# A mixture-of-experts encoder layer: router on the unnormalised rows, two gathers ahead of the experts, token lists from a DRAM table, and the first-layer bias in 4 products per expert

**Profiler page.** How to read it: one execution, slowest core, us unless ns; L and a number is a source line. 1 busy time by engine, 2 the same in 40 slices (tenths; PEclk the granted TensorE clock), 3 DMA queues, 4 the chain that set the end, 5 groups by cost and what they waited for, 6 DMA issues and landing times.

```text
span 1522.9 us, 17962 instructions
## 1 busy us (share of the span) xinstructions
PE 1477.1 (97%) x7082; PEld 1045.4 (69%) x7083; DVE 1233.5 (81%) x1117; ACT 1040.1 (68%) x833; POOL 197.3 (13%) x79
## 2 busy tenths in 40 slices
PE   7999999968999999999999999999999999999995
PEld 6877776455667777777767777777777777777763
DVE  5868855256989988888888888888888888888883
ACT  5645441134877777777777777777777777777773
POOL 0000000001122211111111111111112111111111
PEclk9999999968999999999999999999999999999998
DMA  5221043138999999999999999999999999999982
GB/s 206 83 83 56 28 165 136 52 148 339 354 359 365 370 373 373 364 374 376 376 369 375 372 367 370 376 371 372 375 355 380 370 377 369 369 372 376 372 296 77
DMA packets 92182, 458.48 MB, mean 301 GB/s; under 512 B 8896, under 2 KB 9024, under 8 KB 59264
## 3 DMA queue, kind: packets, MB, share of 16 engines
q1 hardware_dynamic: 82592, 428.24, 73.0%
q0 software_dynamic: 7168, 25.17, 7.5%
q10 hardware_dynamic: 2336, 3.90, 0.7%
HBM read 440.11 MB, written 19.27 MB: 302 GB/s over the span
## 4 chain that ended last, share of the span: by engine, by line
PE 92%; DVE 3%; DMA 2%; issue 1%; ACT 1%; POOL 0%; SPq 0%; POOLq 0%; DVEq 0%; ACTq 0%
PE ps L1515 15%; PE ps L1517 15%; PE ps L1520 15%; PE ps L1529 8%; PE ps L1531 8%; PE ps L1534 8%; PE ps L1270 6%; PE ps L1435 4%; PE ps L1285 3%; DMA HT<-h_rows,place_idx 2%; PE ps L1502 1%; PE ps L1543 1%; PE ps L1508 1%; PE ps L1495 1%; PE ps L1345 1%
## 5 line engine op out<-in xcount | busy, mean ns | idle before, releaser
L1101 DVE TENSOR_TENSOR w_lo<-ring,w_hi 128x2048 fp32r<-128x2048 f32 x384 | 869.8, 2285 | 130.5 <-PE ps L1520 82.8
L663 ACT ACTIVATE w_hi<-ring 128x2048 fp32r<-128x2048 f32 x384 | 732.1, 1916 | 207.6 <-PE ps L1520 180.8
L1515 PE MATMUL ps<-w_hi,ht_hi 128*96 128x512 f32 x1024 | 285.2, 400 | 5.3 <-issue 5.3
L1517 PE MATMUL ps<-w_hi,ht_lo 128*96 128x512 f32 x1024 | 279.3, 395 | 0.0
L1520 PE MATMUL ps<-w_lo,ht_hi 128*96 128x512 f32 x1024 | 277.7, 393 | 0.0
L1517 PEld LDWEIGHTS ps<-w_hi,ht_lo 128*96 128x96 f32 x1024 | 166.7, 163 | 71.5
L1520 PEld LDWEIGHTS ps<-w_lo,ht_hi 128*96 128x96 f32 x1024 | 165.8, 162 | 70.9
L1515 PEld LDWEIGHTS ps<-w_hi,ht_hi 128*96 128x96 f32 x1024 | 159.1, 163 | 63.8 <-issue 6.0
L444 POOL DMA_INDIRECT sums<-HT,place_row x32 | 65.5, 2048 | 933.0 <-ACT HT L699 899.9
L437 POOL DMA_INDIRECT HT<-h_rows,place_idx x32 | 128.6, 4020 | 116.3 <-DVE place_row L1073 107.4
L1529 PE MATMUL ps<-w_hi,act_hi 128*96 128x512 f32 x496 | 137.7, 399 | 0.0
(11 more groups left out here) (241 smaller groups left out, 1313.5 us busy)
## 6 DMA issues: line engine op xcount, KB each, us to landing
ring<-in_w SPq DMA_DIRECT2D x384, 1024.0 KB, 7.1
ring<-in_w_in SPq DMA_DIRECT2D x13, 1024.0 KB, 5.1
ring<-in_w_out SPq DMA_DIRECT2D x2, 2048.0 KB, 11.6
X<-in_x SPq DMA_DIRECT2D x4, 512.0 KB, 6.9
h_rows<-HT ACTq DMA_DIRECT2D x4, 512.0 KB, 2.6
sums<-X SPq DMA_DIRECT2D x4, 512.0 KB, 7.9
out<-sums SPq DMA_DIRECT2D x4, 512.0 KB, 5.8
ring<-in_w_in SPq DMA_DIRECT2D x4, 256.0 KB, 6.1
```

The source lines that it names most:

```text
L663: nc.scalar.activation(w_hi[g % HIGHS][:, :], slot_of(g), ACT.Copy).then_inc(whi_ready, 1)
L1101: TT(w_lo[g % LOWS][:, :], slot_of(g), w_hi[g % HIGHS][:, :].bitcast(f32), ALU.subtract).then_inc(wlo_ready, 1)
L1515: MM(ps[0:CAP, c, :], a_hi, hi[:, c * W:(c + 1) * W], start=k == 0, stop=False)
L1517: MM(ps[0:CAP, c, :], a_lo, hi[:, c * W:(c + 1) * W], start=False, stop=False)
```

**Old kernel.**

| what | value |
|---|---|
| median of 3 runs | 1524.33 us (1522.04 to 1524.95) |
| profiled execution, its time | 1524.72 us |
| profiled execution, its span | 1522.9 us |
| TensorE busy (PE) | 1477.1 us, 97% |
| weight loads (PEld) | 1045.4 us, 69% |
| VectorE busy (DVE) | 1233.5 us, 81% |
| ScalarE busy (ACT) | 1040.1 us, 68% |
| GpSimd busy (POOL) | 197.3 us, 13% |
| mean granted TensorE clock | 0.984 |
| chain that ended last | PE 92%, DVE 3%, DMA 2%, issue 1%, ACT 1% |
| DMA over the span | 458.48 MB, mean 301 GB/s |

**Task.**

```python
def moe_ffn(h, w_router, b_router, w1, b1, w2, b2):
    """Top-4-of-32 routed clamped-SwiGLU experts"""
...
    logits = (ht @ w_router + b_router).astype(jnp.float32)
    top_val, top_idx = lax.top_k(logits, TOP_K)
    gates = jax.nn.softmax(top_val, axis=-1)
...
        u = xb @ w1[e] + b1[e]
        glu = jnp.minimum(u[:, :D_FF], SWIGLU_LIMIT)
        lin = jnp.clip(u[:, D_FF:], -SWIGLU_LIMIT, SWIGLU_LIMIT)
        act = glu * jax.nn.sigmoid(SWIGLU_ALPHA * glu) * (lin + 1.0)
        return act @ w2[e] + b2[e]
...
    y = y_blocks.reshape(P, D).astype(jnp.float32) * gate_buf[:, None]
    out = jax.ops.segment_sum(y, tok_buf, num_segments=T + 1)[:T]
...
def reference(x, positions, norm1_w, w_in, ret_log_decay_fwd, ret_log_decay_bwd, ret_norm_w,
              q_norm_w, k_norm_w, lambda_q1, lambda_k1, lambda_q2, lambda_k2, diff_norm_w,
              w_out, norm2_w, w_router, b_router, w1, b1, w2, b2):
...
        h = rms_norm(x, norm1_w[l])
        proj = h @ w_in[l]
        rq, rk, rv, rg, dq, dk, dv = jnp.split(proj, split_points, axis=-1)
        y_ret = retention_group(...)
        y_diff = diff_attention_group(...)
        mixed = jnp.concatenate([y_ret, y_diff], axis=-1)
        x = x + (mixed @ w_out[l]).astype(x.dtype)
        h2 = rms_norm(x, norm2_w[l])
        x = x + moe_ffn(h2, w_router[l], b_router[l], w1[l], b1[l], w2[l], b2[l])
```

**Patch.** The router multiplies transposed blocks of X, before the norm, by router weights into which the norm's weight was multiplied; the row's factor 1/rms is applied to the logits. Transposes go in halves, the first half of the last block ahead of its last output projection. The one-hot masks are built block by block, and the first two slabs are split before the last block's residual. The gathers of experts 0 and 1 are both issued at the start, into two buffers. One-hot products give the lists of experts 0 to 3 alone; for the others each token writes its number and gate into a zeroed DRAM table (16 indirect DMAs of 128 entries of 8 bytes, in passes 0 and 1), and one DMA reads the table in pass 2. The bias block now holds, for 16 experts, 16 high and 16 low rows in each 32-row group, so that 4 products per expert add both; a second block holds the other 16 experts. The diff, cut to its core:

```diff
--- before.py
+++ after.py
...
+            pool.wait_ge(proj_done, 4 * len(GROUPS))
+            nc.gpsimd.memset(zeros[:, :], 0.0).then_inc(filled, 1)
+            pool.wait_ge(filled, 4)
+            pool.dma_start(table.rearrange("(p r) v -> p (r v)", p=P), zeros[:, :]).then_inc(list_zeroed, 16)
+            pool.wait_ge(list_zeroed, 16)
...
+                nc.gpsimd.indirect_dma_start(to, None, h2_rows, bass.IndirectOffsetOnAxis(ap=idx, axis=0)).then_inc(landed, 16)
...
+            def enter(j):
+
+                nc.gpsimd.indirect_dma_start(table, bass.IndirectOffsetOnAxis(ap=entry_at[:, j:j + 1], axis=0),
+                                             entry[:, j // NB, j % NB, :], None).then_inc(entries_in, 16)
+
+            for b in range(NB):
+                pool.wait_ge(h2_stored[b], 16)
+            pool.wait_ge(idx_ready, 1)
+            fetch(hrow, place_idx[0:CAP, 0:1], row_in)
+            pool.wait_ge(idx_ready, 2)
+            fetch(yrows, place_idx[0:CAP, 1:2], second_in)
             for p in range(NE + 2):
+                if p == 1:
+                    for j in range(8, 16):
+                        enter(j)
                 if p == 2:
                     pool.wait_ge(sums_begun, 16 * (NB + 1))
                 if p >= 2:
-                    put(p - 2, (p - 2) % PLACES)
-                if p + 1 < NE:
-                    pool.wait_ge(hrT_done, p + 1)
-                    fetch(p + 1)
+                    n = p - 2
+                    put(n, place_row[0:CAP, n:n + 1] if n < EARLY else list_row[0:CAP, n:n + 1])
+                n = p + 2
+                if n < NE:
+                    pool.wait_ge(hrT_done, n if p else 1)
+                    if n < EARLY:
+                        pool.wait_ge(idx_ready, n + 1)
+                    if n == EARLY:
+                        pool.wait_ge(list_ready, 2)
+                    fetch(hrow, place_idx[0:CAP, n:n + 1] if n < EARLY else list_idx[0:CAP, n:n + 1], row_in)
+                if p == 0:
+                    pool.wait_ge(entry_ready, 3)
+                    for j in range(8):
+                        enter(j)
 
             def over_pass(n, e, at):
...
+            def XT_out(b, s):
+
+                act.wait_ge(XT_done, 2 * b + s + 1)
+                if b >= 2:
+                    act.wait_ge(lg_done, b - 1)
+                nc.scalar.activation(XT[:, b % 2, s * W:(s + 1) * W], bank(4 + 2 * (b % 2) + s), ACT.Copy).then_inc(XT_ready, 1)
+
+            for b in range(NB):
+                if b >= 1:
+                    XT_out(b - 1, 0)
+                    XT_out(b - 1, 1)
+                if b == NB - 1:
+                    XT_out(b, 0)
+                act.wait_ge(res_ready, 2 * (b + 1))
+                nc.scalar.activation(sqs, X[:, b, :], ACT.Square, accum_out=ssx[:, NB + b:NB + b + 1]).then_inc(sq_x, 1)
+                if b == NB - 1:
+                    XT_out(b, 1)
+                act.wait_ge(sq_x, NB + b + 1)
+                act.wait_ge(ms_x, NB + b + 1)
+                nc.scalar.activation(msx[:, NB + b:NB + b + 1], msx[:, NB + b:NB + b + 1], ACT.Sqrt).then_inc(sd_x, 1)
+                act.wait_ge(h2_ready, b + 1)
+                act.dma_start(h2_v[b], h2[:, b, :]).then_inc(h2_stored[b], 16)
+                if b == 0:
+                    w_high(0, 0)
+                if b == 1:
+                    act.wait_ge(b2_in, 48)
+                    nc.scalar.activation(b2_st[0:3 * NE, :], b2_sb, ACT.Copy).then_inc(b2hi_ready, 1)
+                    w_high(1, 1)
...
+                if n == EARLY:
+                    act.wait_ge(list_in, 16)
+                scale = gate_at[0:CAP, n:n + 1] if n < EARLY else listed[0:CAP, n, 1:2]
+                nc.scalar.activation(yrows, ps[0:CAP, at:at + 2, :], ACT.Copy, scale=scale).then_inc(y_ready, 1)
 
...
+                    if p == 2 and s == 0:
+                        act.wait_ge(entries_in, 16 * TOPK * NB)
+                        act.dma_start(listed[0:CAP].rearrange("p (c e) v -> p c (e v)", c=MAX_CHUNK),
+                                      table.rearrange("(c p e) v -> p c (e v)", c=MAX_CHUNK, p=CAP)).then_inc(list_in, 16)
...
+                STT(logits[:, b, :], bank(2 + b % 2, 0, NE), rsx[:, NB + b:NB + b + 1], pcols("brt"), ALU.mult, ALU.add
+                    ).then_inc(lg_ready, 1)
                 v.wait_ge(lg_ready, b + 1)
                 link(nc.vector.max(top8[:, b, :], logits[:, b, :]))
                 link(nc.vector.max_index(idx8[:, b, :], top8[:, b, :], logits[:, b, :]))
-
+                link(nc.vector.tensor_copy(topf[:, b, 0:TOPK], idx8[:, b, 0:TOPK]))
+                cols = slice(b * NE, (b + 1) * NE)
+                link(TT(chose[:, :, cols], iota_s[:, 0:NE].unsqueeze(1).to_broadcast([P, TOPK, NE]),
+                        spread(topf[:, b, 0:TOPK], NE), ALU.is_equal))
+                link(TT(gated[:, 0:2, cols], chose[:, 0:2, cols], chose[:, 2:4, cols], ALU.add))
+                TT(mask[:, b, :], gated[:, 0, cols], gated[:, 1, cols], ALU.add).then_inc(mask_ready, 1)
+
...
+            v.wait_ge(wr_in, 16)
+            TT(wr_sb, wr_sb, spread(pcols("n2w"), NE), ALU.mult).then_inc(wr_ready, 1)
             for b in range(NB):
+                if b == 2:
+                    choose(0)
+                    v.wait_ge(b2hi_ready, 1)
+                    TT(b2_st[2 * NE:3 * NE, :], b2_sb[2 * NE:3 * NE, :], b2_st[2 * NE:3 * NE, :].bitcast(f32), ALU.subtract
+                       ).then_inc(b2lo_ready, 1)
+                if b == 3:
+                    choose(1)
+                    v.wait_ge(b2lo_ready, 1)
+                    w_low(0)
+                    w_low(1)
                 for s in range(2):
                     w = 2 * b + s
                     v.wait_ge(op_done, w + 1)
                     cell = X[:, b, s * W:(s + 1) * W]
                     TT(cell, bank(w if w < 4 else w % 2), cell, ALU.add).then_inc(res_ready, 1)
+                if b == 3:
+                    choose(2)
                 norm_x(b, NB + b)
                 h2_out(b)
-            v.wait_ge(b2hi_ready, 1)
-            TT(b2_st[2 * NE:3 * NE, :], b2_sb[2 * NE:3 * NE, :], b2_st[2 * NE:3 * NE, :].bitcast(f32), ALU.subtract
-               ).then_inc(b2lo_ready, 1)
-            choose(0)
-            choose(1)
-            choose(2)
             choose(3)
...
+            def entries():
+
+                ranks = gated[:, :, :].rearrange("p k (b e) -> p k b e", b=NB)
+                link(TT(ranks, chose[:, :, :].rearrange("p k (b e) -> p k b e", b=NB),
+                        rank.unsqueeze(1).to_broadcast([P, TOPK, NB, NE]), ALU.mult))
+                spot, place = (logits.rearrange("p b e -> p (b e)")[:, TOPK * NB * i:TOPK * NB * (i + 1)] for i in range(2))
+                link(nc.vector.reduce_sum(spot, ranks.rearrange("p k b e -> p (k b) e"), AX.X))
+                link(TS(place, spot, -1.0, float(NE), ALU.add, ALU.mult))
+                TT(entry_at[:, :].rearrange("p (k b) -> p k b", k=TOPK), place.rearrange("p (k b) -> p k b", k=TOPK),
+                   topf[:, :, 0:TOPK].rearrange("p b k -> p k b"), ALU.add).then_inc(entry_ready, 1)
+                nc.vector.tensor_copy(entry[:, :, :, 0], tokens[:, 0, :, 1].unsqueeze(1).to_broadcast([P, TOPK, NB])
+                                      ).then_inc(entry_ready, 1)
+                TS(entry[:, :, :, 1], gate4.rearrange("p b k -> p k b"), 1.0 / ALPHA, None, ALU.mult).then_inc(entry_ready, 1)
+                v.wait_ge(entry_ready, 3)
+
+            def read_list():
+
+                v.wait_ge(list_in, 16)
+                at, ids, spare = listed[0:CAP, :, 0], list_tmp[0:CAP, 0], list_tmp[0:CAP, 1]
+                link(TS(ids, at, float(T), None, ALU.add))
+                link(TS(spare, at, 0.0, place_id[0:CAP], ALU.is_ge, ALU.mult))
+                TT(list_row[0:CAP], ids, spare, ALU.add).then_inc(list_ready, 1)
+                STT(list_idx[0:CAP], at, 0.0, ids, ALU.is_lt, ALU.mult).then_inc(list_ready, 1)
 
...
             v.wait_ge(gate_done, 1)
             place_gates(0).then_inc(gate_read, 1)
+            hot(1)
             v.wait_ge(gT_ready, 1)
             TT(gates_st[NE:2 * NE, :], ps[NE:2 * NE, 2, :], gates_st[NE:2 * NE, :].bitcast(f32), ALU.subtract
                ).then_inc(gTlo_ready, 1)
+            places(1, 1)
+            place_gates(1).then_inc(gates_read, 1)
             for w in (0, 1, 2, 3, 6, 7):
                 gate_bias(w)
-            w_low(0)
             rows_low(0, 0)
             for w in (4, 5):
                 gate_bias(w)
-            v.wait_ge(b1hi_ready, 1)
-            TT(b1_lo[:, :], b1_sb, b1_hi[:, :].bitcast(f32), ALU.subtract).then_inc(b1lo_ready, 1)
-            w_low(1)
+            entries()
             v.wait_ge(gT_done, 1)
 
             for p in range(NE + 1):
-                if p + 1 < NE:
-                    v.wait_ge(idx_done, p + 1)
-                    hot(p + 1, p + 1)
+                if p + 2 < EARLY:
+                    v.wait_ge(idx_done, p + 2)
```

(138 more changed lines are left out.)

193 lines of the change are left out of this document (89 added, 104 removed).

**Outcome.** Change in run time: -2.4%.

| what | before | after |
|---|---|---|
| median | 1523.18 us (1521.91 to 1524.95, 4 runs) | 1486.88 us (1485.84 to 1487.73, 4 runs) |
| ratio, 95% interval | | 0.9761, 0.9744 to 0.9777 |
| profiled execution, time and span | 1524.72, 1522.9 us | 1485.84, 1484.1 us |
| instructions of TensorE's matmul queue | 7082 | 6730 |

A forecast was written before the change was run, and what follows sets the result against it. TensorE was taken as the bound in the 32 expert passes; 17.4 + 2 + 10.6 + 4.3 + 6 = 40 us, less some 1 us for late entries, gave 1485 us, range 1477 to 1500.

The forecast's parts named there:

- bias term: In the 32 expert passes: the second set of four bias products takes 0.33 us; over 32 experts 10.6 us saved.
- gather term: Early second gather takes away most of the 4.6 us that TensorE waits for gathered rows; 4.3 us in the sum.
- TensorE sets the pace of the passes: In the 32 expert passes slabs follow without a gap; products removed from TensorE's stream shorten the span one for one.
- Index: 17.4 us plus 2 us: Index products, 0.62 us a pass, go from 28 of 32 experts: 17.4 us, perhaps 2 more from slabs restarting sooner.
- Ahead of the experts: 6 us net: Before the passes: raw router, shorter mask and earlier split of slabs 0 and 1, less added work; estimated 6 us net.
- Late entries: 1 us off: Some 1 us taken off the summed gain for late entries.
- strongest rival: Scatters hold GpSimd; fetches of experts 2, 3 and table read come late; TensorE stands 45 us, 1530 us; slower 0.03.
- Shorter passes may turn into waits for slabs: In the passes, 2.8% shorter ones ask for about 383 GB/s; part of the gain may become waits, widening the range.

**Why the prediction was right, and which terms were mis-sized.**

It said 1485 us; the kernel took 1486.9 us. Main cause: the small index products that left TensorE's stream. With them alone put back into 29 passes, unused and waited for by nobody, the kernel took 1507.3 us, 20.4 of the 36.3 us gained. The changed kernel's parts, each put back alone, measure 20.4 us (index), 7.6 us (bias), 6.7 us (router of the last block after its norm) and 2.9 us (gather of expert 1 late), together 37.6 us against a net gain of 36.3 us. That the sum was hit this closely is in part luck: the bias term was 3.0 us too high, and the gather term was too low by an estimated 1.9 us.

- **TensorE sets the pace of the passes, so what leaves its stream shortens the span.** Right. The index products cost 0.69 us a pass, while VectorE's share of the same work, 0.7 us of busy time a pass put back alone, cost nothing (1486.4 us). VectorE at 82% busy is not the bound; TensorE is, whose products follow each other without a gap.
- **Index: 17.4 us plus 2 us for a slower restart of the slab.** Right in mechanism and size. The distance from the first index product to the next slab is 0.62 us, and the group behind it takes 0.99 us to its successor instead of 0.92 or 0.93. 0.69 us x 29 passes is 20.0 us; 20.4 us were measured. The prediction counted 28 experts; 29 index sets left the passes, since the one for expert 1 moved ahead of them.
- **Bias: 0.33 us x 32 = 10.6 us.** This term was mis-sized: with eight products again the kernel took 7.6 us more and a pass 0.23 us more. The prediction took the distance from the second set of four products to the next group as the price of that set. But the switch from the bias to the next group costs something in both kernels: four products leave 0.40 us to the next group, eight leave 0.63 us. The price of removing half is the difference of the two, 0.23 us, not the last distance. The Trainium skill, "TensorE: Matmul & The Clock Gate", Part 3 on packing small matmuls, says that products on different groups of 32 rows run side by side and gives 3.07 times for four of them. This trace agrees that they run side by side: four such products of 512 columns took 0.40 us with the switch, where four on 128 rows take 0.93 us, 2.3 times as long; a second set of four added 0.23 us, a quarter of the 0.93 us. The 3.07 times lies between the two.
- **Ahead of the experts: 6 us net.** The size is right: the first slab started 5.99 us earlier (341.89 to 335.90 us). The prediction gave 6 us as an estimate, with no price for any part, so this closeness is luck too. TensorE's first products on the mask of chosen experts came 5.09 us earlier (325.96 to 320.87 us), although the last residual add came 3.4 us later (310.27 to 313.64 us). The raw router is what made up for that: with the last block routed after its norm, the mask products came at 327.31 us, the first slab started at 342.33 us and the kernel took 6.7 us more. Two things are in this: TensorE stood, that is ran nothing, for 3.8 us until the norm was done in that run, and behind the stand its 16 router products took 3.63 us at a granted clock of 0.50 instead of 1.93 us at 1.00. In the kernel before, TensorE stood 1.4 us for the norm, and 32 router products took 6.88 us with the granted clock at 0.50; the changed kernel makes the same 32 in 1.87 and 1.93 us. The prediction named only the norm and the turn. The Trainium skill, "TensorE: Matmul & The Clock Gate", section "What's actually happening", has the array at 1.2 GHz by default and at 2.4 GHz only while it is kept busy; the granted clocks of 0.50 after a stand and 1.00 without it agree. The changed kernel does not escape this: behind its own stand of 3.3 us for the mask the clock is 0.50 from 323 to 336 us. The other 0.90 us lie between the mask products and the first slab, where TensorE's stand ahead of the slab fell from 3.25 to 0.95 us and part of this went to one more set of index products. In the kernel before VectorE split slab 0 there (2.28 us) ahead of the low part of the gathered rows, for which the first slab waited. Whether the early split or the start with the high parts alone did this was not run.
- **Early gather: 4.3 us.** Right in mechanism, mis-sized low. TensorE's waits for gathered rows (3.5 us in pass 0 and 1.1 us in pass 2) did vanish. The price of the first was not just its length: behind it the granted clock was 0.66 in 364 to 369 us, and two groups of four products took 1.7 us each instead of 0.93, 1.6 us more. Together 5.1 us, which is what pass 0 became shorter by (5.05 us), and 1.1 us in pass 2: an estimate of 6.2 us from the traces, against 4.3. The clock was also 0.66 in 374 to 379 us, behind another stand of 2.0 us, where the changed kernel has the same stand and 1.00; this is some 1.6 us more. Whether the early gather gave them stays open, since with the index products put back, and no wait for rows, the clock fell there as well. With the gather of expert 1 alone issued late in the changed kernel, after two slabs, the kernel took 2.9 us more. TensorE stood 2.0 us there and not 3.5 us, because the gather took 12.1 us instead of 14.9 us; counted from the first slab it was issued 1.5 us later than in the kernel before.
- **Late entries: 1 us off.** Right in size. ScalarE did stand 5.19 us at the head of pass 2 for the scatters, but two slabs were split ahead, and TensorE's steps there are some 0.5 us longer than usual. That is also why the strongest rival (45 us of waiting, 1530 us) did not come: the 16 scatters took GpSimd 40.3 us in all, 2.5 us each, and were done by 398.1 us.
- **Shorter passes may turn into waits for slabs.** This held the upper end of the range and did not happen. In 800 to 870 us the traffic rose from 372 to 383 GB/s with the DMA share at 1.00 before and 1.01 after; a slab landed 7.8 us after its issue instead of 7.1 (medians over the kernel), and neither ScalarE nor TensorE waited for one. A DMA share of 1.00 was no sign of a full stream: in 460 to 1450 us SyncE waited only for TensorE to free a slot before it issued a slab, and no engine behind it waited for a landing.

**What to carry to other kernels.**

Where one engine's instructions follow each other without a gap, look there for small helpers first: here four products of 3 columns each per pass were worth 20.4 of the 36.3 us gained, more than everything else in this change. Price such a helper as the difference between the whole stretch with it and the whole stretch without it, up to the second group behind, since both the switch to the next group and its slow restart belong to the price. A stand of TensorE can cost more than its length: look at the granted clock of the next few microseconds, and add what they would take at the other level. Read this in more than one trace: a stand of 2.0 us at the same place, ahead of the first slab of pass 1, was followed by the full clock in five of the eight traces of this case, and in the other three by groups at half of it.

**What the runs showed that was not expected.**

- With the last block routed after its norm, a stand of 3.8 us cost 6.4 us at the first slab: the granted clock in the 3 us after it was 0.50, and 16 products of 32 columns took 3.63 us instead of 1.93 us.
- The DMA share was 1.00 at 372 GB/s before the change, and after it 11 GB/s more still went through in the same stretch, with landing times longer by 0.7 us (medians over the kernel).
- Four index products of 3 columns each, eight instructions, cost 0.69 us, about three quarters of what four products of 512 columns take (0.93 us). The few columns do not make them cheap.
